# Attention scores of the differential branch: 64-row matmuls in pairs, in blocks of 1024 keys

## The chip, the core and the metric

The kernel runs on one core of a Trainium2 chip. The metric is the time of the whole program on the device, in microseconds (us). Single instructions are given in microseconds or nanoseconds. A program's runs agree within about 0.2%, which is some 7 us here.

## What is computed

One encoder layer over two sequences of 512 and 2048 tokens. Its second branch is differential attention: 4 heads, and in each head two score maps `i` with queries and keys of 64 channels of their own, and one set of values of 128 channels:

```
s = jnp.einsum('ibhqd,ibhkd->ibhqk', qblk, kh) + bias      # i: the two maps, d = 64
p = jax.nn.softmax(s, axis=-1)
a = p[0] - lam * p[1]
return jnp.einsum('bhqk,bhkv->bhqv', a, vh)
```

`bias` is ALiBi, minus a slope times the distance of query and key. The kernel keeps queries and keys as a high part and a low part (`fp32r`), and computes a score as high query times high key, plus high query times low key, plus low query times high key.

## The kernel before

The program is a row of phases (projection, the two directions of gated linear attention, differential attention, cross attention, merge). The change is in the differential phase, `phase_diff`, and in `Ahead`, which holds its keys, queries and bias table and loads the first of them during the phase ahead. Each engine has a program of its own there; semaphores order them.

The work goes by **turns** `t`. A turn `n` is one tile of 128 queries of one head against all its keys. Four turns (one block of 512 queries) are a **group**; the 4 short heads have one group each (16 short turns, 512 keys), the 4 long heads four groups each (64 long turns, 2048 keys). In turn `t` the engines do:

- TensorE: `scores` of turn `t` (names `n`), and for the group that ended before, five turns late (`LAG`, names `o`), `transposes` of the mixed map `a` by a multiplication with the identity, and `values`. A long turn has 4 chunks of 512 keys: in each 4 score matmuls, 4 transposes and one values multiplication, which the compiler issues as two matmul instructions. The first turn of each group opens it (`opens`): there the scores go ahead of the transposes, since these wait for `near_done`, VectorE's mixing of the group before; this turn has `sum_squares` besides, and the next one `spread_scale`.
- VectorE: `bias_max` adds the bias to the scores in PSUM, writes them to `p` in SBUF and keeps the row maximum; then `maximum`, and `combine` (the mix `a` of turn `t - 1`, near half). Once a group it has `normalise` and `scale_output` as well, behind the second chunk.
- ScalarE, in this order: copy of the first transposed unit (`evacuate(o, 0)`, to `aT`), exponential of map 0 of turn `t - 1` over all its keys, `evacuate(o, 1)`, exponential of map 1, `evacuate` 2 and 3.
- GpSimd: the far half of the mix. SyncE: all loads and stores, in one queue.

The scores have two PSUM buffers, `s_ps[:, chunk % 2]`, each with one bank of 512 scores per map. Keys of a head stand in four slots of 512 keys: on the 64 upper partitions the high part, on the 64 lower ones the low part. The high queries stand on both halves, so one matmul of 128 rows gives high times high plus high times low (L1609); the second, L1610, has the low queries above and zeros below (`Ahead.zero`). That is two matmuls of 128 rows for a map and 512 keys.

A slot is loaded again when the last turn of the head that used it has its scores of that chunk (`load_k` waits for `scores_done`), by 4 DMAs of 64 partitions.

Of the kernel before, what the change touches and what calls it, by code (L numbers as in the profile page):

```python
# [8 lines left out]
ALU = mybir.AluOpType  # L9
# [108 lines left out]
class Ahead:  # L118
# [3 lines left out]
    KS = TMAX // KC  # L122

    def __init__(self, nc, ctx, featT, featT_lo, alibi_dram):
        m = Mem(nc, ctx, "ahead")
        self.table = m.sb("table", [P, 2 * self.TMAX - P], side="right")
        self.k = m.sb("k", [P, self.KS, 2, self.KC], FP32R, side="right")
# [3 lines left out]
        self.table_in, self.zeroed = m.sem("table_in"), m.sem("zeroed")  # L131
# [4 lines left out]
    def zero(self, pool):  # L136
        pool.memset(self.q_low[self.HD:, :, :, :].bitcast(FP32), 0.0).then_inc(self.zeroed, 1)

    def load_k(self, sp, s, h, cols):
        HD = self.HD  # L140
        for i in range(2):
            for half, dram, first_block in ((0, self.featT, DK_BLOCK), (1, self.featT_lo, DK_BLOCK - DQ_BLOCK)):
                sp.dma_start(self.k[HD * half:HD * (half + 1), s, i].bitcast(FP32), dram[first_block + h, HD * i:HD * (i + 1), cols]).then_inc(self.k_in[s], 16)

    def load_q(self, sp, b, h, tok):
        HD = self.HD
        for i in range(2):
            rows_of = slice(HD * i, HD * (i + 1))
            for half in range(2):
                sp.dma_start(self.q_high[HD * half:HD * (half + 1), b, i].bitcast(FP32), self.featT[DQ_BLOCK + h, rows_of, tok]).then_inc(self.q_in[b], 16)  # L150
            sp.dma_start(self.q_low[0:HD, b, i].bitcast(FP32), self.featT_lo[h, rows_of, tok]).then_inc(self.q_in[b], 16)
# [997 lines left out]
def phase_gla_backward(nc, used, h, early, ahead, ident, v_dram, o_dram, qb_dram, kb_dram, decb_dram, gain_dram, item_hi, item_lo, hT_hi, hT_lo, w_zg, zg):  # L1149

    with ExitStack() as ctx:
# [50 lines left out]
        def _(sp):  # L1202
# [28 lines left out]
            for n in range(N):  # L1231
# [10 lines left out]
                if n == N // 2 + 2:  # L1242
                    ahead.load_k(sp, 0, 0, slice(0, CH))
# [8 lines left out]
        @block.gpsimd  # L1252
        def _(pool):
            for u in range(dense.count):
                dense.low(pool, u)
                if u == dense.count // 2:
                    pool.wait_ge(dense.lo_split, u + 1)
                    ahead.zero(pool)
                    pool.wait_ge(ahead.zeroed, 1)
# [123 lines left out]
def phase_diff(nc, used, ahead, front, ident, v_dram, lambda_dram, gain_dram, zg, item_hi, item_lo):  # L1383

    with ExitStack() as ctx:
        m = Mem(nc, ctx, "diff")
        HD, G, LAG, TMAX, KC, SLOTS = 64, 4, 5, max(SEQS), 512, 3

# [8 lines left out]
        KS = TMAX // KC  # L1397
        keys = [(n, c) for n, (_, T, _) in enumerate(heads) for c in range(T // KC)]
# [16 lines left out]
        mx = m.sb("mx", [P, SLOTS, 2, TMAX // KC])  # L1415
# [6 lines left out]
        s_ps = m.ps("s_ps", [P, 2, 2, KC])  # L1422
# [38 lines left out]
        class Turn:  # L1461

            def __init__(self, t):
# [3 lines left out]
                if self.live:  # L1467
# [3 lines left out]
                    self.units = self.T // KC  # L1471
                    self.c0 = chunks_before[self.g] + self.j * self.units
# [22 lines left out]
        def _(sp):  # L1495
            def load_k(n):
                head, c = keys[n]
                first, T, h = heads[head]
                s, cols = n % KS, slice(first + c * KC, first + (c + 1) * KC)
                if n >= KS:  # L1500
                    old, oc = keys[n - KS]
                    sp.wait_ge(scores_done, chunks_before[first_group[old + 1]] - heads[old][1] // KC + oc + 1)
                ahead.load_k(sp, s, h, cols)

            def load_q(g):
                head, t0 = groups[g]
                b, h = g % 2, heads[head][2]
                if g >= 2:
                    sp.wait_ge(scores_done, chunks_before[g - 1])
# [26 lines left out]
            load_k(2)  # L1536
            load_k(3)
# [57 lines left out]
        def _(pe):  # L1595
            pe.wait_ge(ahead.zeroed, 1)

            def scores(n, c):
                chunk = n.c0 + c
                key, b = keys.index((n.head, c)), n.g % 2  # L1600
                if n.opens_group and n.j == 0 and c == 0:
                    pe.wait_ge(q_in[b], 96 * (n.g // 2 + 1))
                if n.opens_head:
                    pe.wait_ge(k_in[key % KS], 64 * (key // KS + 1))
                if chunk >= 2:
                    pe.wait_ge(biased, 2 * chunk - 2)
# [4 lines left out]
                done.then_inc(scores_done, 1)  # L1611
# [37 lines left out]
            for t in range(LAST + 1):  # L1649
# [77 lines left out]
        def _(dve):  # L1727
# [9 lines left out]
            def bias_max(n, c):  # L1737
# [8 lines left out]
                start = TMAX - P - n.tile * P + c * KC  # L1746
                for i in range(2):
                    dve.tensor_tensor_reduce(out=p[:, n.slot, i, c * KC:(c + 1) * KC], in0=s_ps[:, (n.c0 + c) % 2, i],  # L1748
                                             in1=table[:, start:start + KC], scale=1.0, scalar=-3.0e38, op0=ALU.add, op1=ALU.max,
                                             accum_out=mx[:, n.slot, i, c:c + 1]).then_inc(biased, 1)  # L1750

            def maximum(n):
                if n.n >= SLOTS:
                    dve.wait_ge(p_ready, 2 * (n.n - SLOTS) + 2)
                dve.wait_ge(biased, 2 * (n.c0 + n.units))
# [710 lines left out]
```

## Time and profile before

| | |
|---|---|
| median of 3 runs | 3430.58 us (3430.36 to 3437.41) |
| the profiled execution, its own time | 3429.18 us |
| its span in the trace | 3427.3 us |
| TensorE busy, of the span | 3292.8 us, 96% |
| VectorE, ScalarE, GpSimd busy | 59%, 39%, 36% |
| the differential phase | about 2043 to 2745 us |

An engine's busy share is a mean over all phases. TensorE's durations overlap, because matmuls are pipelined: what a matmul costs there is the distance of its start from the next one's. PEld is TensorE's load of the stationary operand, which runs beside the matmul ahead of it. The trace names VectorE's instruction of `bias_max` CUSTOM_DVE_ANT_0, and its read of the maximum DVE_READ_ACCUMULATOR2_ANT.

### The profile page before, as it was taken

The page shows a single profiled execution, that of the slowest core. Times are in us where ns is not written, and L with a number is a line of the kernel's source. Part 1 is how long each engine was busy: PE and PEld are TensorE (multiplying, and loading weights), DVE is VectorE, ACT ScalarE, POOL GpSimd, SP SyncE. Part 2 cuts the span into 40 slices and gives each one's busy share as a digit, 9 for nine tenths or more (in the row PEclk, how much of TensorE's full clock was granted, in tenths as well). Part 3 has the DMA queues.
Part 4 walks back from the last instruction along what each step waited for, and adds up shares of the span by engine and source line. Part 5 has one row for each costly group of instructions (what it writes and reads, how often), then busy time and mean ns, then how long its engine had stood idle before and what let it go on. Part 6 is the DMA issues. An engine that isn't in the chain of part 4 may idle for free. (4 is left out here: it accounts for less than half of the span.)

```text
span 3427.3 us, 50692 instructions
## 1 busy us (share of the span) xinstructions
PE 3292.8 (96%) x18872; PEld 2560.2 (75%) x18872; DVE 2014.2 (59%) x4689; ACT 1325.2 (39%) x2165; POOL 1220.0 (36%) x511
## 2 busy tenths in 40 slices
PE   7999999999999999999999987999999978999998
PEld 6888888877877777777777764666666556888887
DVE  3222312227556655665658788888888656556654
ACT  3111111113433433343333335676666555233322
POOL 3322313343333333333333335777777533000000
PEclk9999999999999999999999999999999999999999
DMA  6545544555454544544348964221221256666562
GB/s 212 181 157 182 169 154 163 183 200 177 141 175 132 188 142 127 185 140 137 121 164 287 331 215 138 59 75 48 73 71 38 99 209 240 224 233 227 185 215 77
DMA packets 317906, 554.88 MB, mean 162 GB/s; under 512 B 35421, under 2 KB 114525, under 8 KB 317662
## 3 DMA queue, kind: packets, MB, share of 16 engines
q1 hardware_dynamic: 266510, 471.26, 42.5%
q10 hardware_dynamic: 51152, 80.38, 6.4%
q8 instruction: 151, 2.47, 0.3%
q14 instruction: 93, 0.76, 0.1%
HBM read 382.03 MB, written 169.50 MB: 161 GB/s over the span
## 5 line engine op out<-in xcount | busy, mean ns | idle before, releaser
L731 POOL TENSOR_TENSOR glaf_w_lo<-early_raw,glaf_w_hi 128x1024 fp32r<-128x1024 f32 x140 | 346.3, 2474 | 661.6 <-ACT glaf_w_hi L705 661.6
L760 PE MATMUL glaf_dense_acc<-h_hi,glaf_w_hi 128*128 128x512 f32 x1120 | 451.7, 403 | 4.1 <-ACT glaf_dense_out L714 4.1
L760 PE MATMUL glaf_dense_acc<-h_lo,glaf_w_hi 128*128 128x512 f32 x1120 | 439.3, 392 | 0.0
L760 PE MATMUL glaf_dense_acc<-h_hi,glaf_w_lo 128*128 128x512 f32 x1120 | 436.9, 391 | 0.0
L1748 DVE CUSTOM_DVE_ANT_0 front_p<-diff_s_ps,ahead_table 128x512 f32<-128x512 f32 x544 | 346.7, 686 | 58.0 <-PE diff_s_ps L1610 56.7
L514 POOL TENSOR_TENSOR proj_w_lo<-early_raw,proj_w_hi 128x1024 fp32r<-128x1024 f32 x84 | 204.5, 2437 | 479.2 <-DVE proj_w_hi L476 479.2
L1571 POOL TENSOR_SCALAR front_p<-front_p,diff_ratio 128x1024 f32<-128x1024 f32 (+1 forms) x80 | 270.4, 3379 | 178.3 <-DVE diff_ratio L1768 178.3
L1691 ACT ACTIVATE front_p<-front_p,diff_neg_max 128x2048 f32<-128x2048 f32 (+1 forms) x160 | 278.9, 1744 | 9.9 <-DVE diff_neg_max L1758 9.9
L1634 PE MATMUL diff_oT_ps<-diff_aT,diff_v 128*128 128x512 f32 x544 | 274.9, 606 | 6.1 <-ACT diff_aT L1685 6.1
L1609 PE MATMUL diff_s_ps<-ahead_k,ahead_q_high 128*128 128x512 f32 x544 | 246.3, 453 | 19.0 <-DVE diff_mx L1748 9.9
L201 PE MATMUL proj_acc<-h_hi,proj_w_hi 128*128 128x512 f32 x672 | 262.8, 391 | 0.0
L203 PE MATMUL proj_acc<-h_hi,proj_w_lo 128*128 128x512 f32 x672 | 261.6, 389 | 0.0
L202 PE MATMUL proj_acc<-h_lo,proj_w_hi 128*128 128x512 f32 x672 | 261.5, 389 | 0.0
L760 PEld LDWEIGHTS glaf_dense_acc<-h_hi,glaf_w_hi 128*128 128x128 f32 x1120 | 211.7, 189 | 52.6 <-issue 7.9
L760 PEld LDWEIGHTS glaf_dense_acc<-h_hi,glaf_w_lo 128*128 128x128 f32 x1120 | 211.1, 188 | 45.7
L1138 DVE COPY_PREDICATED glaf_att<-glaf_picked,glaf_att_ps 128x256 f32<-128x256 int32 x280 | 146.9, 525 | 165.2 <-PE glaf_att_ps L902 158.3
L760 PEld LDWEIGHTS glaf_dense_acc<-h_lo,glaf_w_hi 128*128 128x128 f32 x1120 | 212.0, 189 | 40.1
L1685 ACT ACTIVATE diff_aT<-diff_t_ps 128x512 f32<-128x512 f32 x272 | 159.7, 595 | 179.0 <-PE diff_t_ps L1623 178.9
L1623 PEld LDWEIGHTS diff_t_ps<-all_ident,diff_a 128*128 128x128 f32 x1088 | 134.4, 142 | 123.0 <-issue 96.4
L1610 PE MATMUL diff_s_ps<-ahead_k,ahead_q_low 128*128 128x512 f32 x544 | 218.1, 401 | 0.0
L393 ACT ACTIVATE proj_out<-proj_acc 128x512 f32<-128x512 f32 (+1 forms) x93 | 55.7, 599 | 411.7 <-PE proj_acc L203 394.3
L476 DVE CAST proj_w_hi<-early_raw 128x1024 fp32r<-128x1024 f32 x84 | 59.6, 715 | 251.0 <-PE proj_acc L203 251.0
(216 smaller groups left out, 7186.0 us busy)
## 6 DMA issues: line engine op xcount, KB each, us to landing
early_raw<-in_w_zg SPq DMA_DIRECT2D x180, 512.0 KB, 4.9
early_raw<-in_w_stream SPq DMA_DIRECT2D x80, 512.0 KB, 3.7
scratch_zg<-glaf_dense_out SPq DMA_DIRECT2D x140, 256.0 KB, 2.3
items_raw<-in_w_br SPq DMA_DIRECT2D x120, 256.0 KB, 3.0
merge_gate<-scratch_zg SPq DMA_DIRECT2D x120, 256.0 KB, 3.1
scratch_featT<-proj_out ACTq DMA_DIRECT2D x80, 256.0 KB, 2.3
items_br_hi<-scratch_item_hi SPq DMA_DIRECT2D x60, 256.0 KB, 5.8
items_br_lo<-scratch_item_lo SPq DMA_DIRECT2D x60, 256.0 KB, 6.7
```

The source lines that it names most:

```text
L201: pe.matmul(out, a_hi, b_hi, start=first, stop=False)
L202: pe.matmul(out, a_hi, b_lo, start=False, stop=False)
L203: return pe.matmul(out, a_lo, b_hi, start=False, stop=last)
L514: pool.tensor_tensor(lo, raw_of(n), hi, ALU.subtract).then_inc(lo_split, 1)
L731: pool.tensor_tensor(self.w_lo[:, s], self.raw[:, u % self.RAW], self.w_hi[:, s], ALU.subtract).then_inc(self.lo_split, 1)
L760: done = pe.matmul(self.acc[:, u % self.banks], a, x, start=i == 0, stop=i == self.PER - 1)
L1571: pool.tensor_scalar(p[:, o.slot, 1, half], p[:, o.slot, 1, half], ratio[:, o.slot:o.slot + 1], None, ALU.mult).then_inc(far_scaled, 1)
L1609: pe.matmul(s_ps[:, chunk % 2, i], q_high[:, b, i, cols], k[:, key % KS, i], start=True, stop=False)
L1610: done = pe.matmul(s_ps[:, chunk % 2, i], q_low[:, b, i, cols], k[:, key % KS, i], start=False, stop=True)
L1634: pe.matmul(oT_ps[:, :], v[:, o.head % 2, kt], aT[:, unit % 2], start=kt == 0, stop=kt == o.nk - 1).then_inc(values_done, 1)
L1691: act.activation(p[:, o.slot, i, 0:o.T], p[:, o.slot, i, 0:o.T], ACT.Exp, bias=neg_max[:, o.slot, i:i + 1], scale=SLOPES[o.h], accum_out=s ...
L1748: dve.tensor_tensor_reduce(out=p[:, n.slot, i, c * KC:(c + 1) * KC], in0=s_ps[:, (n.c0 + c) % 2, i], in1=table[:, start:start + KC], scale ...
```

## The change

1. The two key parts no longer share the 128 rows. In long heads the 64 upper rows hold (high and low part of) the first 512 keys of a block of 1024 (`WIDE`), the 64 lower rows the second 512 (`part`). Queries, high and low, stand on both halves. A map and 1024 keys take three pairs of 64-row matmuls, where they took four matmuls of 128 rows.
2. In short heads the two halves hold the two maps (`short_scores`).
3. A PSUM buffer is now a map with 1024 keys, and the unit that `scores_done` and `biased` count is one map with up to 1024 keys. `bias_max` has one instruction of 1024 columns in place of two of 512. A short turn writes a half of both buffers, and waits until both maps of the turn before have been read.
4. The order on TensorE: both maps of 1024 keys directly behind each other (`both_maps`), twice in a long turn.
5. Two key slots (`KS`) of 1024 keys in place of four of 512, loaded by 8 DMAs each in long heads. Queries take 8 DMAs where they took 6. The zeros go, and so does GpSimd's write of them.

```diff
-    KS = TMAX // KC
+    KS = 2
-        self.k = m.sb("k", [P, self.KS, 2, self.KC], FP32R, side="right")
+        self.k = m.sb("k", [P, self.KS, 2, 2, self.KC], FP32R, side="right")
...
+                half = i if part is None else part
+                sp.dma_start(self.k[HD * half:HD * (half + 1), s, low, i].bitcast(FP32), dram[first_block + h, HD * i:HD * (i + 1), cols]).then_inc(self.k_in[s], 16)
...
+                    sp.wait_ge(scores_done, scores_before[first_group[old + 1]] - score_units(heads[old][1]) + 2 * oc + 2)
+                for part in range(chunks_of(head)):
+                    start = first + c * WIDE + part * KC
+                    ahead.load_k(sp, s, h, slice(start, start + KC), part if chunks_of(head) > 1 else None)
...
-                for i in range(2):
-                    pe.matmul(s_ps[:, chunk % 2, i], q_high[:, b, i, cols], k[:, key % KS, i], start=True, stop=False)
-                    done = pe.matmul(s_ps[:, chunk % 2, i], q_low[:, b, i, cols], k[:, key % KS, i], start=False, stop=True)
+                if unit >= 2:
+                    pe.wait_ge(biased, unit - 1)
...
+                for step, (queries_of, low) in enumerate(((q_high, 0), (q_high, 1), (q_low, 0))):
+                    for part in parts:
+                        on = slice(HD * part, HD * (part + 1))
+                        done = pe.matmul(s_ps[:, i, part], queries_of[on, b, i, cols], k[on, key % KS, low, i], start=step == 0, stop=step == 2)
+                done.then_inc(scores_done, 1)
+
+            def short_scores(n):
...
+                if n.c0:
+                    pe.wait_ge(biased, n.c0)
...
+            def both_maps(n, wide, units):
+                if wide == 0 and units == 2:
+                    short_scores(n)
+                else:
+                    for c in range(2 * wide, min(2 * wide + 2, units)):
+                        scores(n, c)
...
                 if opens:
-                    for c in range(min(2, nu)):
-                        scores(n, c)
-                for c in range(2):
-                    if c < ku:
-                        transposes(o, c)
-                    if c < nu and not opens:
-                        scores(n, c)
+                    both_maps(n, 0, nu)
+                for c in range(min(2, ku)):
+                    transposes(o, c)
+                if not opens:
+                    both_maps(n, 0, nu)
...
-                for c in range(max(ku, nu - 2)):
-                    if c < ku:
-                        values(o, c)
+                for c in range(min(2, ku)):
+                    values(o, c)
                     if c + 2 < ku:
                         transposes(o, c + 2)
-                    if c + 2 < nu:
-                        scores(n, c + 2)
+                both_maps(n, 1, nu)
+                for c in range(2, ku):
+                    values(o, c)
```

TensorE's order in a long turn, before, from its first transposes (L1623) on; L1609 and L1610 are the score matmuls with high and low queries, L1634 is `values`:

```order
L1623 MATMUL diff_t_ps<-all_ident,diff_a 128x128 x4
L1609 MATMUL diff_s_ps<-ahead_k,ahead_q_high 128x512
L1610 MATMUL diff_s_ps<-ahead_k,ahead_q_low 128x512
L1609 MATMUL diff_s_ps<-ahead_k,ahead_q_high 128x512
L1610 MATMUL diff_s_ps<-ahead_k,ahead_q_low 128x512
L1634 MATMUL diff_oT_ps<-diff_aT,diff_v 128x512
L1623 MATMUL diff_t_ps<-all_ident,diff_a 128x128 x4
```

These are the second chunk of such a turn, its first `values` and the third chunk's transposes: scores stood between any two groups of transposes. The same engine over a whole long turn now, where L1657 are the transposes, L1621 the scores and L1668 `values`:

```order
L1657 MATMUL diff_t_ps<-all_ident,diff_a 128x128 x8
L1621 MATMUL diff_s_ps<-ahead_k,ahead_q_high 128x512 x4
L1621 MATMUL diff_s_ps<-ahead_k,ahead_q_low 128x512 x2
L1621 MATMUL diff_s_ps<-ahead_k,ahead_q_high 128x512 x4
L1621 MATMUL diff_s_ps<-ahead_k,ahead_q_low 128x512 x2
L1668 MATMUL diff_oT_ps<-diff_aT,diff_v 128x512
L1657 MATMUL diff_t_ps<-all_ident,diff_a 128x128 x4
L1668 MATMUL diff_oT_ps<-diff_aT,diff_v 128x512
L1657 MATMUL diff_t_ps<-all_ident,diff_a 128x128 x4
```

Twelve score matmuls of 64 rows stand together, and there are two such blocks in a turn, with the other work of 128 rows between them; the first and the second `values` now have only transposes between them.

SyncE's queue at the change to the next long head, where its keys are loaded. Before:

```order
L143 DMA ahead_k<-scratch_featT 64x512 [waits diff_scores_done]
L143 DMA ahead_k<-scratch_featT_lo 64x512
L143 DMA ahead_k<-scratch_featT 64x512
L143 DMA ahead_k<-scratch_featT_lo 64x512
L143 DMA ahead_k<-scratch_featT 64x512 [waits diff_scores_done]
```

and now:

```order
L142 DMA ahead_k<-scratch_featT 64x512 [waits diff_scores_done]
L142 DMA ahead_k<-scratch_featT_lo 64x512
L142 DMA ahead_k<-scratch_featT 64x512
L142 DMA ahead_k<-scratch_featT_lo 64x512
L142 DMA ahead_k<-scratch_featT 64x512
L142 DMA ahead_k<-scratch_featT_lo 64x512
L142 DMA ahead_k<-scratch_featT 64x512
L142 DMA ahead_k<-scratch_featT_lo 64x512
L142 DMA ahead_k<-scratch_featT 64x512 [waits diff_scores_done]
```

Four loads stood behind one wait, and the new head's first score waited for these four; now there are eight, and it waits for eight.

## Rows read from the trace of the kernel before

**Rows 1.** Busy us of each engine in two stretches, granted clock, DMA share, GB/s.

```profile
2043.00:2065.00 22.00, 16.09 (x40) 9.90 (x41) 14.66 (x56) 10.96 (x27) 9.91 (x11) 0.60 0.80 246
2107.00:2700.00 593.00, 583.82 (x2598) 393.15 (x2598) 524.92 (x1562) 405.03 (x537) 427.08 (x157) 0.99 0.20 59
```

**Rows 2.** Waits of TensorE, 2107 to 2700 us: in total, times, longest.

```profile
PE diff_s_ps L1609 <- DVE diff_mx L1748: 6.7, 6, 2.9
```

**Rows 3.** TensorE in one long turn: start, duration, line, count.

```profile
2505.37 0.60 PE L1623 MATMUL diff_t_ps<-all_ident,diff_a 128*128 128x128 f32 x4
...
2506.05 0.40 PE L1610 MATMUL diff_s_ps<-ahead_k,ahead_q_low 128*128 128x512 f32 x1
2506.28 0.40 PE L1609 MATMUL diff_s_ps<-ahead_k,ahead_q_high 128*128 128x512 f32 x1
...
2506.74 0.60 PE L1623 MATMUL diff_t_ps<-all_ident,diff_a 128*128 128x128 f32 x4
...
2508.12 1.02 PE L1634 MATMUL diff_oT_ps<-diff_aT,diff_v 128*128 128x512 f32 x2
...
2508.98 0.60 PE L1623 MATMUL diff_t_ps<-all_ident,diff_a 128*128 128x128 f32 x4
...
2514.28 0.60 PE L1623 MATMUL diff_t_ps<-all_ident,diff_a 128*128 128x128 f32 x4
```

**Rows 4.** TensorE in the phase ahead, around 64-row matmuls (64\*128 is rows\*columns).

```profile
1775.72 0.39 PE L760 MATMUL glab_dense_acc<-h_lo,glab_w_hi 128*128 128x512 f32 x1
1776.03 0.72 PE L1281 MATMUL glab_o_ps<-glab_state,glab_qb 64*128 64x128 f32 x8
1776.68 0.66 PE L1285 MATMUL glab_d_ps<-glab_v,glab_kb 128*64 128x128 f32 x8
```

**Rows 5.** Those 64-row matmuls: durations in ns, least, median, most.

```profile
L1281 PE MATMUL glab_o_ps<-glab_state,glab_qb x160: 272/272/373, 1776.0 to 2022.9; 64*128 64x128 f32 x160
```

**Rows 6.** All engines around the opening turn of a group.

```profile
2485.37 0.16 DVE L1757 TENSOR_REDUCE diff_neg_max<-diff_mx 128x2 f32<-128x8 f32 x1
...
2486.16 1.28 DVE L1771 SCALAR_TENSOR_TENSOR diff_a<-front_p,diff_ratio 128x1024 f32<-128x1024 f32 x1
...
2487.50 1.09 PE L1623 MATMUL diff_t_ps<-all_ident,diff_a 128*128 128x128 f32 x8
...
2488.19 0.60 ACT L1685 ACTIVATE diff_aT<-diff_t_ps 128x512 f32<-128x512 f32 x1 [1.25 <-PE diff_t_ps L1623]
...
2488.68 1.99 ACT L1691 ACTIVATE front_p<-front_p,diff_neg_max 128x2048 f32<-128x2048 f32 x1
...
2490.67 0.58 ACT L1685 ACTIVATE diff_aT<-diff_t_ps 128x512 f32<-128x512 f32 x1
...
2491.57 1.02 PE L1634 MATMUL diff_oT_ps<-diff_aT,diff_v 128*128 128x512 f32 x2
```

**Rows 7.** VectorE: the score instruction, one directly behind another.

```profile
2504.41 0.68 DVE L1748 CUSTOM_DVE_ANT_0 front_p<-diff_s_ps,ahead_table 128x512 f32<-128x512 f32 x1
...
2505.02 0.68 DVE L1748 CUSTOM_DVE_ANT_0 front_p<-diff_s_ps,ahead_table 128x512 f32<-128x512 f32 x1
```

**Rows 8.** SyncE's key loads at a change of head, and TensorE just ahead of them.

```profile
2392.02 0.60 PE L1623 MATMUL diff_t_ps<-all_ident,diff_a 128*128 128x128 f32 x4
...
2393.16 0.39 PE L1610 MATMUL diff_s_ps<-ahead_k,ahead_q_low 128*128 128x512 f32 x1
```

**Rows 9.** The same loads in SyncE's queue: first and eighth of sixteen.

```profile
2393.58 0.45 SPq L143 DMA_DIRECT2D ahead_k<-scratch_featT  x1
...
2397.91 0.60 SPq L143 DMA_DIRECT2D ahead_k<-scratch_featT_lo  x1
```

**Rows 10.** Key loads by tensor: count, KB each, median us from issue to landing.

```profile
ahead_k<-scratch_featT_lo SPq DMA_DIRECT2D x40, 128.0 KB, 2.9
```

**Rows 11.** TensorE in a short turn, at the beginning of the phase.

```profile
2052.85 0.63 PE L1610 MATMUL diff_s_ps<-ahead_k,ahead_q_low 128*128 128x512 f32 x1
2053.28 0.63 PE L1609 MATMUL diff_s_ps<-ahead_k,ahead_q_high 128*128 128x512 f32 x1
```

More of the change, by code:

```diff
@@ L1395, in phase_diff, with score_units, chunks_of, loads_until @@
         chunks_before = [G * sum(units[:i]) for i in range(NG + 1)]
-        KS = TMAX // KC
-        keys = [(n, c) for n, (_, T, _) in enumerate(heads) for c in range(T // KC)]
+        def score_units(T):
+            return 2 * -(-T // WIDE)
+        scores_before = [G * sum(score_units(heads[n][1]) for n, _ in groups[:i]) for i in range(NG + 1)]
+        KS = ahead.KS
+        keys = [(n, c) for n, (_, T, _) in enumerate(heads) for c in range(-(-T // WIDE))]
+        def chunks_of(head):
+            return min(heads[head][1], WIDE) // KC
+        def loads_until(n):
+            return 4 * sum(chunks_of(head) for head, _ in keys[n % KS:n + 1:KS])
         k, q_high, q_low, table = ahead.k, ahead.q_high, ahead.q_low, ahead.table
@@ L1595, in _ @@
         def _(pe):
-            pe.wait_ge(ahead.zeroed, 1)
             def scores(n, c):
[L1599 to L1602, printed above, removed]
+                unit, b = n.c0 + c, n.g % 2
+                wide, i = divmod(c, 2)
+                if n.opens_group and c == 0:
+                    pe.wait_ge(q_in[b], 128 * (n.g // 2 + 1))
@@ new lines, in scores @@
+                if unit >= 2:
+                    pe.wait_ge(biased, unit - 1)
+                cols = slice(n.j * P, (n.j + 1) * P)
+                parts = range(n.width // KC)
+                key = keys.index((n.head, wide))
+                if n.opens_head and i == 0:
+                    pe.wait_ge(k_in[key % KS], 16 * loads_until(key))
+                for step, (queries_of, low) in enumerate(((q_high, 0), (q_high, 1), (q_low, 0))):
+                    for part in parts:
+                        on = slice(HD * part, HD * (part + 1))
+                        done = pe.matmul(s_ps[:, i, part], queries_of[on, b, i, cols], k[on, key % KS, low, i], start=step == 0, stop=step == 2)
@@ L1607, in scores @@
                 cols = slice(n.j * P, (n.j + 1) * P)
-                for i in range(2):
-                    pe.matmul(s_ps[:, chunk % 2, i], q_high[:, b, i, cols], k[:, key % KS, i], start=True, stop=False)
-                    done = pe.matmul(s_ps[:, chunk % 2, i], q_low[:, b, i, cols], k[:, key % KS, i], start=False, stop=True)
-                done.then_inc(scores_done, 1)
+                for step, (queries_of, low) in enumerate(((q_high, 0), (q_high, 1), (q_low, 0))):
+                    for i in range(2):
+                        on = slice(HD * i, HD * (i + 1))
+                        done = pe.matmul(s_ps[:, i, 0], queries_of[on, b, i, cols], k[on, key % KS, low, i], start=step == 0, stop=step == 2)
+                        if step == 2:
+                            done.then_inc(scores_done, 1)
@@ L1745, in bias_max @@
                 dve.wait_ge(scores_done, n.c0 + c + 1)
[L1746 to L1750, printed above, removed]
+                wide, i = divmod(c, 2)
+                start = TMAX - P - n.tile * P + wide * WIDE
+                dve.tensor_tensor_reduce(out=p[:, n.slot, i, wide * WIDE:wide * WIDE + n.width],
+                                         in0=s_ps[:, i].rearrange("p a c -> p (a c)")[:, 0:n.width],
+                                         in1=table[:, start:start + n.width], scale=1.0, scalar=-3.0e38, op0=ALU.add, op1=ALU.max,
+                                         accum_out=mx[:, n.slot, i, wide:wide + 1]).then_inc(biased, 1)
             def maximum(n):
@@ L1754, in maximum @@
                     dve.wait_ge(p_ready, 2 * (n.n - SLOTS) + 2)
[L1755 removed]
+                dve.wait_ge(biased, n.c0 + n.units)
                 step = Chain(dve, max_steps, 2 * n.n)
[L1757 removed]
+                step(dve.tensor_reduce(neg_max[:, n.slot], mx[:, n.slot, :, 0:n.units // 2], AXX, ALU.max))
                 dve.tensor_scalar(neg_max[:, n.slot], neg_max[:, n.slot], -SLOPES[n.h], None, ALU.mult).then_inc(max_steps, 1)
```

46 lines of the change are left out of this document (19 added, 27 removed).

## The prediction

> **What bounds the kernel now.** I read the busy times by stretch first, then TensorE's waits, then single turns. In the long part of the phase, 2107 to 2700 us, TensorE is busy for 583.8 of 593 us at full clock, VectorE for 525, ScalarE 405, GpSimd 427 [rows 1]. TensorE's largest wait there, for VectorE, is 6.7 us in six times [rows 2]. So the long turns go at TensorE's pace, with VectorE next, and every tenth of a microsecond in a long turn counts 64 times, while a faster VectorE by itself gives nothing. One long turn runs from 2505.37 to 2514.28, that is 8.91 us [rows 3]. Its parts by the distance of starts: a score matmul 0.23 (2506.05 to 2506.28), so four 0.93; four transposes and four scores together 1.37 (2505.37 to 2506.74), so four transposes 0.44; one `values`, two instructions, 0.86 (2508.12 to 2508.98) [rows 3]. Four times 0.44 + 0.93 + 0.86 is 8.9: no gap is left in the turn, and no price is paid for going from one kind of work to another.
>
> **The score matmuls.** A long turn has 16 now, 3.73 us. It gets 24 of 64 rows. What they cost hangs on whether the two of a pair run at the same time. The phase ahead has such a case: eight instructions of 64 rows, on the two row halves in turn [rows 4]. They start at 1776.03 and span 0.72; the shortest takes 0.27 [rows 5], so the last starts at 1776.48. The first is recorded with up to 0.37, 0.10 longer than the rest [rows 5], which is its wait for its weights: it truly starts at 1776.13. Eight instructions in three steps from 1776.13 to 1776.48, if they go in pairs, make a step of 0.12, and a single instruction of the same 128 columns costs 0.11 (a quarter of the 0.44). A pair costs what one costs. Twelve pairs of 512 columns: 2.80 us, 0.93 less.
>
> **The change of tiling.** The same rows show its price. The last dense matmul of 128 rows starts at 1775.72 and is worth 0.23; the 64-row ones truly start at 1776.13: 0.41 apart, so 0.18 to 0.19 are lost. Out of them: last start 1776.48, the next kind at 1776.68 and 0.10 for its weights, 0.30 in all where a step is 0.11: 0.19 to 0.20 lost [rows 4, 5]. TensorE runs empty and then loads weights with nothing beside it. A long turn has two score blocks, so four such changes, 0.78 us. Net a long turn takes 8.91 - 0.93 + 0.78 = 8.76, a gain of only 0.15 to 0.16. The Trainium skill ("TensorEngine Tiling (Array Packing)", "Key Properties") says that a change of tiling mode drains TensorE, and by that rule the trace agrees; the same page's "Theoretical Speedup" has up to 2x for row tiling, and by this alone, with no price for the change, the sum would be 64 times 0.93, 60 us less.
>
> **VectorE.** Two instructions of 512 columns cost 0.61 each (2504.41 to 2505.02) [rows 7]. One of 1024 isn't in the trace: at most 1.28, as VectorE's mix of 1024 columns [rows 6], and below 1.22, two times 0.61, if a fixed part is saved. I take 1.2. VectorE so gives back a little and stays below TensorE. The buffers: unit 2 of a turn needs unit 0 read, some 4 us ahead; covered. If that cover goes, each late tenth is paid in every turn.
>
> **The opening turn of a group.** Here the new order meets two waits. First: the transposes need VectorE's mix. In the turn ahead the last score pair starts at 8.76 - 1.72 (two `values`) - 0.20 - 0.23 = 6.6, is seen by VectorE 0.42 later (as SyncE sees scores, 2393.16 to 2393.58) [rows 8, 9]; VectorE then ends the last two units at 6.3 + 2.4 = 8.7, and from its maximum to the end of the mix it needs 2.07 (2485.37 to 2487.44) [rows 6]: 10.8, or 2.1 into the opening turn. TensorE wants the transposes at 0.19 + 1.40 + 0.20 = 1.8. Today they follow the mix by 0.06 too (2487.44, 2487.50), a wait of the same kind; I count 0.2 more. Second: ScalarE copies unit 0, does one exponential of 2 us, and only then copies unit 1. Today the copy of unit 1 starts 3.17 us behind the first transposes and ends at 3.75; TensorE comes to the second `values` at 4.07 [rows 6]. Of these 4.07, 0.93 are scores that now stand elsewhere: it comes at 3.14, and waits 0.65. In the other turns both score blocks' work keeps 3.95 between them, just enough. A group: 4 times -0.155, +0.2, +0.65 is +0.2; 15 full groups +3 us.
>
> **Key loads.** At a change of long head the first score now needs eight loads where it needed four. They start when the last turn has its first two units: 0.87 + 0.19 + 5 times 0.233 + 0.42 = 2.65 us into it (today 1.56: 2392.02 to 2393.58) [rows 8, 9]. The eighth issues 4.33 later [rows 9] and lands 2.9 behind that [rows 10]: 9.9. The turn wants them at 8.95: 0.95 late, of which 0.4 is then not waited ahead of the transposes. Three changes of head: +2 us. At the first long head the second slot waits for the last short turn, and its 7.2 us meet a use some 5 us on: +2 us. The two more query DMAs and the zeros that GpSimd no longer writes lie in idle queues; nothing.
>
> **Short turns.** They no longer have a second score buffer: TensorE starts only when VectorE has read both maps of the turn before. At the beginning the clock is granted at 0.60 [rows 1], mostly its lower level, 1.2 GHz, and a score step is 0.43 (2052.85 to 2053.28) [rows 11]: three steps 1.3 and a latency of 0.4 to 0.6 are 1.8, against VectorE's own 1.2 to 1.3 between two turns' scores. I take 0.5 for six turns, +3 us; nothing at full clock (0 to 8 for all 16 turns).
>
> **Sum.** +3 + 2 + 2 + 3 = +10, on the profiled execution's 3429.2: 3439. The median of the runs shown is 1.4 us above that execution; I forecast 3440 us.
>
> **The rivals.**
> Faster: the switch costs less here. The rows for it are of other matmuls (full fp32 of 128 columns on the 64-row side); nothing shows it behind a 64-row matmul of 512 columns. At 0.10 a turn gains 0.38 more, 64 turns 24 us, of which ScalarE's copy of unit 1 and the opening turns take some 4 back: 3420. It decides from about 0.155 downward (10 us over 256 changes).
> A pair costs more than one: both halves stream 512 columns, write two banks and need two weight loads. At a third above one, 0.31, 768 pairs cost 60 us more, less the 5 of waits that this hides: 3495. The rows with 0.12 to 0.11 speak against. The Trainium skill ("TensorE: Matmul & The Clock Gate", "Measured speedup vs the span model") has 3.07x for four row tiles of 512 columns; its shortfall is of that size.
> The change doesn't do what it says: the halves run one after the other. Then 12 further steps of 0.23 a turn, 64 turns, 179 us: about 3615. The 64-row rows speak against it clearly.
> Between forecast and the first rival: the opening turn's waits are smaller than walked, 0.2 in place of 0.85, and the loads in time: 3427 to 3433, no change that can be told.
>
> **Numbers.** The forecast's own case, 3432 to 3456: 0.53, a quarter of it within the bound. Cheaper switches, 3410 to 3426: 0.25. The small waits, 3426 to 3433: 0.09. Dearer pairs: 0.09. One after the other: 0.04. Within 0.2% is 3424 to 3437, about what a measurement tells from no change. So faster 0.26, same 0.22, slower 0.52. The range for 8 in 10 is 3417 to 3462.
>
> **What would show it.** Right: two score starts under 0.02 apart, a pair every 0.23; 0.4 us between the last start of a score block and the true start of what follows; a long turn of 8.75; opening turns where the second `values` waits for ScalarE, 0.65; one wait for keys at each head. Wrong: if a plain turn is below 8.5, the switch was mis-sized; if above 9.2, the pairs.

## The result

| | before | changed |
|---|---|---|
| median | 3436.10 us (3430.36 to 3438.77, 5 runs) | 3454.06 us (3449.17 to 3456.24, 5 runs) |
| profiled execution, its span | 3429.18, 3427.3 us | 3456.24, 3454.4 us |

The ratio is 1.0053, 95% interval 1.0042 to 1.0063: slower by 18 us. The two profiled executions lie 27 us apart, since that of before was a quick one and that of the changed kernel a slow one. So I compare the differential phase from the start of its first score to the start of its last `values`: 692.0 and 688.0 us in two profiles of the kernel before, 704.2 and 704.5 in two of the changed one. By the means that is 14.4 us of the 18; the other 3.6 lie outside the phase.

### The profile page after: what moved, and what is told of

It reads as the page before. It is cut to its first block and busy times, and to the rows that moved or that the text cites. A ratio compares the mean times of both kernels' runs of the same rounds, so it can differ in the third digit from the quotient of the medians.

```text
span 3454.4 us, 51298 instructions
## 1 busy us (share of the span) xinstructions
PE 3296.3 (95%) x19416; PEld 2517.7 (73%) x19416; DVE 1993.8 (58%) x4177; ACT 1324.1 (38%) x2165; POOL 1215.5 (35%) x510
## 5 line engine op out<-in xcount | busy, mean ns | idle before, releaser
L1780 DVE CUSTOM_DVE_ANT_0 front_p<-diff_s_ps,ahead_table 128x1024 f32<-128x1024 f32 (+1 forms) x288 | 323.4, 1160 | 89.8 <-PE diff_s_ps L1621 78.6
L1668 PE MATMUL diff_oT_ps<-diff_aT,diff_v 128*128 128x512 f32 x544 | 286.7, 628 | 13.1 <-ACT diff_aT L1717 13.1
L1657 PEld LDWEIGHTS diff_t_ps<-all_ident,diff_a 128*128 128x128 f32 x1088 | 132.2, 143 | 121.7 <-issue 94.4
L201 PE MATMUL merge_acc<-items_br_hi,items_w_hi 128*128 128x512 f32 x480 | 188.6, 393 | 8.4 <-PEq L1886 6.0
L1621 PE MATMUL diff_s_ps<-ahead_k,ahead_q_high 64*128 64x512 f32 x1024 | 176.2, 421 | 13.6 <-DVE diff_mx L1780 7.9
```

Of the source, the lines that this page charges most:

```text
L201: pe.matmul(out, a_hi, b_hi, start=first, stop=False)
L1621: done = pe.matmul(s_ps[:, i, part], queries_of[on, b, i, cols], k[on, key % KS, low, i], start=step == 0, stop=step == 2)
L1668: pe.matmul(oT_ps[:, :], v[:, o.head % 2, kt], aT[:, unit % 2], start=kt == 0, stop=kt == o.nk - 1).then_inc(values_done, 1)
L1780: dve.tensor_tensor_reduce(out=p[:, n.slot, i, wide * WIDE:wide * WIDE + n.width], in0=s_ps[:, i].rearrange("p a c -> p (a c)")[:, 0:n.width],
```

## The profile after

The stretches that answer to [rows 1], the first two counted from this execution's first score (us in the stretch, busy us of PE, PEld, DVE, ACT, POOL, granted clock, DMA share, GB/s):

```profile
2055.60:2075.60 20.00, 11.68 (x41) 6.26 (x42) 13.90 (x52) 8.75 (x22) 7.74 (x8) 0.50 0.84 248
2075.60:2115.60 40.00, 33.34 (x142) 18.48 (x141) 33.40 (x118) 23.60 (x57) 21.97 (x22) 0.86 0.56 151
2107.00:2700.00 593.00, 562.79 (x3031) 336.87 (x3030) 495.78 (x1054) 394.16 (x532) 416.31 (x159) 0.99 0.24 70
```

The same 20 and 40 us behind the first score in the kernel before:

```profile
2043.20:2063.20 20.00, 14.27 (x35) 8.51 (x35) 14.48 (x55) 9.25 (x23) 8.54 (x10) 0.59 0.78 245
2063.20:2103.20 40.00, 31.51 (x131) 20.21 (x130) 34.59 (x124) 25.66 (x60) 23.03 (x24) 0.95 0.52 151
```

The granted clock is lower in both stretches of the changed kernel, 0.50 (all of it at 1.2 GHz) and 0.86.

In the long part every engine is less busy than in [rows 1], so nothing new is the bound by its work; TensorE is nearly always at full clock (0.99) and sits idle for 30 us instead of 9. (The phase began 12 us later in this profile; a stretch moved by as much, 2119.4 to 2712.4, has 563.48 us of PE, much the same.) TensorE's waits there, which answer to [rows 2] (us in total, times, longest):

```profile
PE diff_t_ps L1657 <- DVE diff_a L1804: 8.9, 16, 2.0
PE diff_s_ps L1621 <- DVE diff_mx L1780: 7.9, 11, 3.1
PE diff_oT_ps L1668 <- ACT diff_aT L1717: 7.7, 14, 0.9
PE diff_s_ps L1621 <- DMA ahead_k<-scratch_featT_lo: 5.5, 7, 2.3
```

Three of the four are those of the prediction: transposes for the mix, `values` for ScalarE's copy, scores for the keys. A plain long turn, which answers to [rows 3] (start, duration, line, count):

```profile
2526.70 1.04 PE L1657 MATMUL diff_t_ps<-all_ident,diff_a 128*128 128x128 f32 x8
2527.67 0.74 PE L1621 MATMUL diff_s_ps<-ahead_k,ahead_q_high 64*128 64x512 f32 x4
2528.25 0.40 PE L1621 MATMUL diff_s_ps<-ahead_k,ahead_q_low 64*128 64x512 f32 x2
2528.48 0.63 PE L1621 MATMUL diff_s_ps<-ahead_k,ahead_q_high 64*128 64x512 f32 x4
2528.95 0.39 PE L1621 MATMUL diff_s_ps<-ahead_k,ahead_q_low 64*128 64x512 f32 x2
2529.27 0.70 PE L1668 MATMUL diff_oT_ps<-diff_aT,diff_v 128*128 128x512 f32 x1
...
2535.46 1.04 PE L1657 MATMUL diff_t_ps<-all_ident,diff_a 128*128 128x128 f32 x8
```

The turn takes 8.76 us (2526.70 to 2535.46), as forecast to the hundredth. The two of a pair start 3 to 4 ns apart. The low queries' pairs start 0.70 apart for three steps (2528.25 to 2528.95), 0.23 to 0.24 a pair. The first `values` is recorded with 0.70 where the low pairs have 0.39 to 0.40 and such a `values` elsewhere 0.59: it waits 0.10 for its weights and truly starts at 2529.37, 0.42 behind the last pair's start.

The opening turn of a group, all that the two waits hang on:

```profile
2506.27 0.74 PE L1621 MATMUL diff_s_ps<-ahead_k,ahead_q_high 64*128 64x512 f32 x4
...
2507.03 1.28 DVE L1804 SCALAR_TENSOR_TENSOR diff_a<-front_p,diff_ratio 128x1024 f32<-128x1024 f32 x1
...
2507.55 0.39 PE L1621 MATMUL diff_s_ps<-ahead_k,ahead_q_low 64*128 64x512 f32 x2
...
2508.37 1.09 PE L1657 MATMUL diff_t_ps<-all_ident,diff_a 128*128 128x128 f32 x8 [0.44 <-DVE diff_a L1804]
2509.07 0.60 ACT L1717 ACTIVATE diff_aT<-diff_t_ps 128x512 f32<-128x512 f32 x1 [1.43 <-PE diff_t_ps L1657]
...
2509.56 2.00 ACT L1723 ACTIVATE front_p<-front_p,diff_neg_max 128x2048 f32<-128x2048 f32 x1
2510.12 1.10 PE L1668 MATMUL diff_oT_ps<-diff_aT,diff_v 128*128 128x512 f32 x2
...
2511.06 0.60 PE L1657 MATMUL diff_t_ps<-all_ident,diff_a 128*128 128x128 f32 x4
...
2511.55 0.58 ACT L1717 ACTIVATE diff_aT<-diff_t_ps 128x512 f32<-128x512 f32 x1
...
2512.18 1.13 PE L1668 MATMUL diff_oT_ps<-diff_aT,diff_v 128*128 128x512 f32 x2 [0.53 <-ACT diff_aT L1717]
```

VectorE's mix ends at 2508.31, the transposes follow 0.06 behind; they could have come 0.43 behind the last pair, at 2507.98, so 0.39 is lost. In the kernel before, the last score ahead of this place stands here:

```profile
2487.10 0.40 PE L1610 MATMUL diff_s_ps<-ahead_k,ahead_q_low 128*128 128x512 f32 x1
```

and the transposes came at 2487.50 [rows 6], 0.40 behind it where a step is 0.23. So 0.17 was lost there already, and 0.22 is new.

The copy of unit 1 stands behind an exponential of 2 us and ends at 2512.13. The trace gives the second `values` a wait of 0.53. By the distance of starts more is lost: 1.12 from the transposes ahead of it (2511.06 to 2512.18), where a plain turn has 0.44:

```profile
2530.23 0.60 PE L1657 MATMUL diff_t_ps<-all_ident,diff_a 128*128 128x128 f32 x4
2530.67 1.02 PE L1668 MATMUL diff_oT_ps<-diff_aT,diff_v 128*128 128x512 f32 x2
```

That is 0.68. Together 0.22 and 0.68, less 4 x 0.155 of shorter turns, make 0.28. The groups show 0.30: 38.02 us from one group's sum of squares to the next, 37.72 before.

VectorE's score instruction in the long part, which answers to [rows 7]:

```profile
L1780 DVE CUSTOM_DVE_ANT_0 front_p<-diff_s_ps,ahead_table 128x1024 f32<-128x1024 f32 x245 | 289.7, 1219 | 75.8 <-PE diff_s_ps L1621 75.7
```

By distance it costs 1.14 (2508.24 to 2509.38 in the opening turn), against two of 0.61.

A change of long head. SyncE's queue, answering to [rows 9] (first, eighth, ninth and sixteenth of the loads):

```profile
2413.38 0.45 SPq L142 DMA_DIRECT2D ahead_k<-scratch_featT  x1
...
2417.71 0.60 SPq L142 DMA_DIRECT2D ahead_k<-scratch_featT_lo  x1
2418.35 0.59 SPq L142 DMA_DIRECT2D ahead_k<-scratch_featT  x1
...
2422.82 1.12 SPq L142 DMA_DIRECT2D ahead_k<-scratch_featT_lo  x1
```

and TensorE's two score blocks of the turn that needs them:

```profile
2420.80 0.74 PE L1621 MATMUL diff_s_ps<-ahead_k,ahead_q_high 64*128 64x512 f32 x4 [0.27 <-DMA ahead_k<-scratch_featT_lo]
...
2426.36 0.74 PE L1621 MATMUL diff_s_ps<-ahead_k,ahead_q_high 64*128 64x512 f32 x4 [1.10 <-DMA ahead_k<-scratch_featT_lo]
```

There are two waits at a head. The bigger one is for the second slot, whose loads have stood in the queue behind the first eight; the last of them leaves at 2422.82 only. Short turns at the beginning, answering to [rows 11]:

```profile
2058.73 1.22 PE L1636 MATMUL diff_s_ps<-ahead_k,ahead_q_high 64*128 64x512 f32 x4 [1.49 <-DVE diff_mx L1780]
...
2061.88 1.22 PE L1636 MATMUL diff_s_ps<-ahead_k,ahead_q_high 64*128 64x512 f32 x4 [1.51 <-DVE diff_mx L1780]
```

A turn takes 3.15 us here, and TensorE is idle for half of it.

## The experiments

In each table of numbers, "phase" is start of the first score to start of the last `values` and "group" the distance of two sums of squares in the long part, both from the one profiled execution. The medians of before are those of runs beside the kernel on the same chip.

| kernel | time, before | ratio, 95% | phase | group |
|---|---|---|---|---|
| before again | 3436.31, 3435.19 | 1.0006 (0.9996 to 1.0016) | 688.0 | 37.72 |
| changed again | 3452.30, 3435.71 | 1.0049 (1.0036 to 1.0063) | 704.5 | 38.03 |
| 128 rows, new order | 3452.76, 3435.71 | 1.0050 (1.0037 to 1.0064) | 704.5 | 38.48 |
| four score blocks | 3474.74, 3435.71 | 1.0121 (1.0104 to 1.0137) | 726.6 | 39.43 |
| copy first | 3443.56, 3435.71 | 1.0031 (1.0019 to 1.0043) | 693.3 | 37.40 |
| loads by map | 3444.19, 3435.19 | 1.0029 (1.0020 to 1.0039) | 696.2 | 38.03 |
| short turns, two buffers | 3448.53, 3435.19 | 1.0039 (1.0024 to 1.0055) | 701.3 | 38.0 |
| the three, squares moved too | 3436.77, 3435.19 | 1.0005 (0.9996 to 1.0014) | 688.7 | 37.77 |
| the three repairs | 3434.63, 3435.13 | 0.9996 (0.9988 to 1.0004) | 686.6 | 37.41 |
| before, copy first | 3432.33, 3435.13 | 0.9991 (0.9982 to 1.0000) | 689.3 | 37.73 |
| half the squares | 3431.36, 3431.84 | 0.9997 (0.9988 to 1.0006) | 683.3 | 37.40 |
| the same with 128 rows | 3434.06, 3431.84 | 1.0005 (0.9997 to 1.0014) | 689.3 | 37.84 |

**Both kernels again**, without an edit, for the spread of the phase.

> The changed kernel once more, without an edit, to tell what repeats. [...] Theory B (loads and the missing zero write slow the phase ahead too): the phase starts at 2055 us again, with the same 3.3 us wait for glab_total. Total 3450 to 3456.

> The kernel before, without an edit, for a second trace of it. Theory A (what differs ahead of the phase are half-clock stretches that fall differently in each execution): its phase 692 us again with groups of 37.7, and a start of the phase anywhere from 2043 to 2052 us. Theory B (the changed kernel slows the phase ahead): start at 2043 again. Ratio 1.000.

The phase repeats within 0.3 us in the changed kernel and within 4 in the kernel before. It began at 2046.7 us in the changed kernel's second profile, where the first had 2055.6, so theory B's late start did not repeat. Single runs differ by more than the 0.2% given at the beginning: 3429.60 to 3445.45 in this series of the kernel before.

The 4 us have a place. The group from the fourth to the fifth sum of squares goes at a lower granted clock in one profile of the kernel before and not in the other:

| kernel | this group, us | granted clock in it |
|---|---|---|
| before, two profiles | 40.93, 37.71 | 0.92, 1.00 |
| changed, two profiles | 40.55, 40.59 | 0.92, 0.92 |
| 128 rows, new order | 38.48 | 1.00 |
| loads by map | 38.03 | 1.00 |

A stretch at 1.2 GHz in this group costs 2.5 to 3.2 us, and the same kernel has it in one execution and not in another. A difference of that size in a single profile's phase is therefore no effect of an edit by itself.

**128 rows in the new order.** Everything of the change but the pairs:

```diff
-                for step, (queries_of, low) in enumerate(((q_high, 0), (q_high, 1), (q_low, 0))):
-                    for part in parts:
...
+                for part in parts:
+                    pe.matmul(s_ps[:, i, part], q_high[:, b, i, cols], k[:, key % KS, part, i], start=True, stop=False)
+                    done = pe.matmul(s_ps[:, i, part], q_low[:, b, i, cols], k[:, key % KS, part, i], start=False, stop=True)
```

> The new order, the new buffers of 1024 keys and the 8 key loads, but scores by matmuls of 128 rows as before: no change of tiling, 16 score matmuls in a long turn. Theory A (pairing gains 0.93 and the four changes of tiling take 0.8 of it, the rest of the loss is the order, the buffers and the loads): a plain long turn of 8.91 us again (8.76 with pairs), the second values of the opening turn still 0.65 us late, a group of 38.3 to 38.5, head changes 1 to 2 us longer, total about that of the changed kernel, 3450 to 3458. Rival (the tiling itself is what slows the phase, the order costs nothing): a group of 37.7, total as before, 3431 to 3438.

The plain turn is 8.90 (2481.18 to 2490.08), the group 0.46 longer than with pairs, and the time is the same 3453 us. So the loss against the kernel before is there without any 64-row matmul, as theory A had it. The pairs' gain in the groups, 13 or 14 times 0.46, some 6 us, is lost at the beginning: up to the fifth sum of squares this kernel takes 140.3 us, with pairs 146.7 and 146.8. Of these 6.4 us, 2.1 are the group of the table above (40.55 at 0.92, 38.48 at 1.00). Its first 20 and the next 40 us:

```profile
2051.00:2071.00 20.00, 15.09 (x31) 8.57 (x32) 14.86 (x55) 9.23 (x23) 7.78 (x9) 0.50 0.87 256
2071.00:2111.00 40.00, 32.31 (x135) 20.08 (x133) 35.57 (x125) 25.64 (x61) 24.35 (x25) 0.98 0.48 140
```

The first stretch runs at 0.50 as with pairs, but the next at 0.98 and not 0.86.

**Four score blocks in a turn** in place of two, one map each, so four more changes of tiling and nothing else to compute:

```diff
-                for c in range(min(2, ku)):
-                    transposes(o, c)
-                if not opens:
-                    both_maps(n, 0, nu)
+                for c in range(2):
+                    if c < ku:
+                        transposes(o, c)
...
+                        scores(n, c)
```

> The changed kernel with its two score blocks of a plain long turn split into four, other work of 128 rows between them as before the change: four more changes of tiling in a plain turn, two more in an opening one, same matmuls. Theory A (each change costs 0.20 us: 0.10 until TensorE is empty, 0.10 for weights loaded with nothing beside): a plain turn of 9.55, the late second values of the opening turn gone (a score block stands ahead of it), a group of 40.0 to 40.2, total 3484 to 3490. Rival (only the first change in a turn costs, or half of it hides): a plain turn below 9.2, a group below 39, total below 3470.

A plain turn, from its first transposes to the next turn's:

```profile
2496.67 0.60 PE L1657 MATMUL diff_t_ps<-all_ident,diff_a 128*128 128x128 f32 x4
2497.20 0.73 PE L1621 MATMUL diff_s_ps<-ahead_k,ahead_q_high 64*128 64x512 f32 x4
2497.78 0.39 PE L1621 MATMUL diff_s_ps<-ahead_k,ahead_q_low 64*128 64x512 f32 x2
2498.10 0.66 PE L1657 MATMUL diff_t_ps<-all_ident,diff_a 128*128 128x128 f32 x4
...
2506.17 0.38 PE L1657 MATMUL diff_t_ps<-all_ident,diff_a 128*128 128x128 f32 x2
```

9.50 us, 0.74 more: 0.185 for each change of tiling, by the distance of starts. The group was expected at 40.1 and is 39.43: The expectation took the wait for ScalarE's copy in the opening turn as gone. With scores between the `values` that for the mix is gone as well, which I had left out.

**ScalarE's copy of unit 1 ahead of the first exponential:**

```diff
-                if e:
-                    exponentials(e, 0)
                 if ku > 1:
                     evacuate(o, 1)
                 if e:
+                    exponentials(e, 0)
                     exponentials(e, 1)
```

> The changed kernel with ScalarE's copy of transposed unit 1 ahead of the first exponential in place of behind it. Theory A (in the opening turn the second values waits 0.65 us for this copy): that wait goes, a group of 37.3 to 37.5, total 8 to 10 us below the changed kernel, 3443 to 3447. Rival (the wait only moves: exponentials end later, VectorE's mix with them, and the next group's transposes wait more): a group of 38.0 or more, total 3452 or more.

The group falls by 0.62, nearly the 0.68 that the distances gave, and the phase by 11 us. **The same edit in the kernel before:**

> The kernel before, with one edit: ScalarE copies unit 1 of the output ahead of its first exponential. Theory A: the long wait for this copy exists only in the new order, where no scores stand between the transposes and the second values (0.93 us of scores stood there, rows of before: the copy ended 3.75 behind the first transposes, the values came at 4.07). So the edit gives the kernel before nothing: groups at 37.7 to 37.9, ratio 0.999 to 1.001 or slightly above, since the copy now may hold up the exponentials. Rival B: the copy late behind the exponential costs the kernel before as much as the changed one; then groups fall by 0.6 to 37.1, the phase by 8 us, ratio 0.997 to 0.998.

The group stays at 37.73, and a gain of 3 us in the median has an interval that reaches to none. The long wait belongs to the new order, in which no scores stand between the transposes and the second `values`.

**Keys loaded and awaited map by map**, so that a first score needs four loads again:

```diff
-                    pe.wait_ge(k_in[key % KS], 16 * loads_until(key))
+                    pe.wait_ge(k_in[2 * (key % KS) + i], 16 * loads_until(key))
```

> The changed kernel with a semaphore of its own for each map's keys: the four loads of map 0 first, as soon as the slot's map 0 is read, and map 0's scores wait for these alone. Theory A (the changed kernel's three head changes wait 1 to 2 us for eight loads): head changes of 38.0, as other groups, at most 0.3 more; phase 4 to 5 us below 704. Rival (the late loads are hidden by the later wait for VectorE's mix): phase 702 or more.

The groups at the head changes go from 39.07, 39.95 and 39.15 to 38.02, 38.39 and 38.03: 3.7 us. The part up to the fifth sum of squares is 4.3 us shorter, but of that only 1.4 lie in the stretch with the wait at the first long head (21.90 to 20.54 between the second and third sum). Another 2.5 are the group of the table above, where no key wait stands and only the clock differs; whether the edit brought that isn't shown. So of the 8.2 us by which the phase falls, 5.1 stand where keys were waited for; I had forecast 4.

**Two score buffers in turn for the short turns:**

```diff
-                if n.c0:
-                    pe.wait_ge(biased, n.c0)
+                if n.n >= 2:
+                    pe.wait_ge(biased, n.c0 - 2)
```

> The changed kernel with short turns that write the two halves of a PSUM buffer in turn, so that a turn's scores no longer wait for VectorE to read the turn before. Theory A (the single buffer costs 0.5 to 0.65 us in each of the first turns at half clock, little after): the first five turns 2.6 us apart again on VectorE, phase 3 to 5 us below 704. Rival (short turns hang on the exponentials and copies of ScalarE): phase 702 or more.

3 us of the phase come back.

**The three together, and the sum of squares moved ahead of the transposes**, to fill TensorE's wait for the mix:

> The changed kernel with all repairs together: the copy ahead of the exponential, loads by map, two buffers in short turns, and in opening turns the sum of squares ahead of the transposes, which fills the 0.5 us that these wait for VectorE's mix. Theory A: a group of 36.9 (four turns of 8.76, 0.86 and 0.90), the phase 677 to 682 us, total 3426 to 3432, faster than the kernel before by 0.1 to 0.3%. Rival (with these waits gone VectorE or ScalarE becomes the bound): a group of 37.3 or more, phase 686 or more.

The group is 37.77, not 36.9. TensorE's waits in this kernel, 2107 to 2700:

```profile
PE diff_oT_ps L1670 <- ACT diff_aT L1721: 12.1, 29, 1.3
PE diff_s_ps L1622 <- DVE diff_mx L1783: 8.0, 11, 3.1
PE diff_t_ps L1659 <- DVE diff_a L1807: 1.4, 2, 1.0
```

The wait for the mix is gone and that for ScalarE's copies has come twice a group in its place.

**The three without the squares:**

> The changed kernel with three repairs together: ScalarE copies unit 1 ahead of its first exponential (as e3_copy_first), the key loads wait and are waited for map by map (as e4_loads_by_map), the short turns have two score buffers in turn (as e5_short_two_buffers). Unlike in e6_all_four VectorE's sum of squares stays where the changed kernel has it. Theory A (each repair takes away a wait of its own, and what spoiled the sum in e6_all_four was the moved sum of squares): groups at 37.4 us as in e3_copy_first (37.72 before), groups at head changes at 37.8 or below, the phase 704.3 - 13 x 0.62 - 3.2 - 3 = 690 or some us less, the time 3430 to 3437, ratio to the kernel before 0.998 to 1.000. Rival B (the repairs are in each other's way whatever VectorE does with its squares): groups of 37.7 or more, as in e6_all_four, ratio 1.0005 or above. Rival C (the copy's gain in e3_copy_first was an accident of that execution): groups at 38.0, ratio 1.003.

The group is 37.41, and 37.41 to 37.75 at the changes of head, as theory A had it. Savings of 11.1, 8.2 and 3.1 us alone make 17.8 together. The time is that of the kernel before.

**Half of the squares ahead of the transposes:**

```diff
+                early = G // 2 if g is not None and ku > 1 and nu else 0
+                if early:
+                    sum_squares(g, 0, early)
```

> e7_three_repairs with one edit: in the opening turn TensorE sums the squares of two of the group's four row blocks ahead of the transposes and the other two behind them (e6_all_four had all four ahead, e7_three_repairs none). In e7_three_repairs TensorE still waits 5.7 us in 12 opening turns for VectorE's mix, 0.48 each; the four column sums take 0.93, so two of them fill 0.47. The cover of the first copy shrinks from 0.93 to 0.47; in the changed kernel the copy ended at 2509.67 and the first values started at 2510.12, so 0.45 was to spare. Theory A (wait and cover can both be met by half): groups at 37.41 - 0.40 = 37.0 us, no wait above 0.1 in an opening turn, phase 681, ratio to the kernel before 0.997 to 0.999. Rival B (what is filled ahead of the transposes comes back as a wait for the copy): groups at 37.4 or above, ratio 0.9996.

It came out as rival B had it: the group stays at 37.40. TensorE and then ScalarE in its opening turn:

```profile
2484.01 0.61 PE L1679 MATMUL diff_n_ps<-diff_ones,diff_sq 128*128 128x1 f32 x4
2484.52 1.09 PE L1659 MATMUL diff_t_ps<-all_ident,diff_a 128*128 128x128 f32 x8
...
2490.81 0.70 PE L1670 MATMUL diff_oT_ps<-diff_aT,diff_v 128*128 128x512 f32 x1 [0.43 <-ACT diff_aT L1724]
```

```profile
2485.22 1.09 ACT L1724 ACTIVATE diff_aT<-diff_t_ps 128x512 f32<-128x512 f32 x2 [1.44 <-PE diff_t_ps L1659]
2486.19 2.01 ACT L1730 ACTIVATE front_p<-front_p,diff_neg_max 128x2048 f32<-128x2048 f32 x1
...
2488.17 2.00 ACT L1730 ACTIVATE front_p<-front_p,diff_neg_max 128x2048 f32<-128x2048 f32 x1
...
2490.16 1.08 ACT L1724 ACTIVATE diff_aT<-diff_t_ps 128x512 f32<-128x512 f32 x2
```

The third `values` comes 6.29 behind the transposes. In the kernel without this edit the same two stand here:

```profile
2495.23 1.09 PE L1659 MATMUL diff_t_ps<-all_ident,diff_a 128*128 128x128 f32 x8 [0.45 <-DVE diff_a L1805]
...
2501.51 0.70 PE L1670 MATMUL diff_oT_ps<-diff_aT,diff_v 128*128 128x512 f32 x1
```

6.28. From the mix to the third `values` runs one chain: transposes, two copies, two exponentials of 2 us, the next copy. Without the edit it decided the third `values` already: the last score pair stands at 2501.01, and the `values` 0.50 behind it where 0.32 is usual (2528.95 to 2529.27). So filling TensorE's wait at the head of the chain only moves it to the chain's end. A copy of unit 2 between the two exponentials might cut it; that wasn't tried.

**The same with 128 rows**, to have the pairs' worth with the repairs in place (the edit is that of the second experiment):

> e9_half_the_squares with the score matmuls of 128 rows in place of the pairs (full rows of keys, zeros in the lower half of the low queries, as in e1_128_rows_new_order); order, buffers and repairs are those of e9_half_the_squares. It says what the pairs are worth with all else equal. Theory A (the pairs' own gain is 0.155 a plain turn as in the traces, 8.91 against 8.76, and is no longer hidden by waits): groups 0.62 longer than those of e9_half_the_squares, 37.6; the phase 64 x 0.155 = 10 us longer, ratio to the kernel before 1.000 to 1.002. Rival B (in the short turns the full rows keep TensorE busier, so that less half clock takes the 10 us back): groups 0.6 longer, but the phase within 4 us of e9_half_the_squares.

The group is 0.44 longer, not 0.62; the phase 6.0 longer. TensorE's wait for ScalarE's copies between 2160 and 2640 us is 2.0 us with 128 rows,

```profile
PE diff_oT_ps L1674 <- ACT diff_aT L1728: 2.0, 12, 0.2
```

and 5.2 with pairs:

```profile
PE diff_oT_ps L1670 <- ACT diff_aT L1724: 5.2, 12, 0.4
```

0.27 a group: the chain takes back a good part of what the pairs give. The medians are 2.7 us apart, with ratios whose intervals overlap.

## Why the forecast came out

Forecast 3440, measured 3454 beside 3436 before: the sign and the range held, the size was +10 and is +18. Some 5 us of the distance from 3440 to 3454 are in the base alone: 3430.6 was the median of the three runs of before that were known, 3436.1 is that of five. By its steps:

- **Pairs.** Right. Two 64-row matmuls cost what one of 128 rows does: 0.23 to 0.24 a pair against 0.23. The Trainium skill ("TensorE: Matmul & The Clock Gate", "Measured speedup vs the span model") measures a shortfall for four row tiles; with the two of this kernel the trace shows none, and the rival that drew on it fell.
- **Change of tiling.** Right: 0.42 from the last pair's start, 0.185 for each change by the kernel with four blocks, forecast 0.19 to 0.20. The Trainium skill ("TensorEngine Tiling (Array Packing)", "Key Properties") has the drain; the trace agrees.
- **Plain long turn.** 8.76, as forecast.
- **VectorE.** 1.14 where I took 1.2; it decided nothing.
- **Opening turn.** Both waits are there. That for the mix costs 0.22 more than before, forecast 0.2; that for the copy 0.68 by distance, forecast 0.65. Group +0.30, forecast +0.2.
- **Key loads.** The step that failed: I walked the first eight loads of a head and took the second slot as covered. Its loads stand in the same queue behind them, and TensorE waits again, 1.10 after 0.27. "Three changes of head: +2 us" measured 3.8 by the groups there. At the first long head the wait was 2.35, forecast 2. Loading by map takes back 5.1 of this and 8.2 us of the phase in all, where I had 4.
- **Short turns.** The wait is there: 3.15 us a turn against 2.52 to 2.59 before (the distance of VectorE's first score instructions), 0.6 where I took 0.5. The second buffer gives 3 us back, as forecast. The sum used the clock of before; the granted clock was 0.50 and 0.86 in the two stretches, where it had been 0.59 and 0.95. What of the loss is the clock's isn't separated.
- **Not in the sum at all.** 3.6 us lie outside the phase. The times of the profiled executions, less their phase, leave 2737.2, 2747.8 and 2743.1 us in the three of the old order and 2741.4 to 2752.0, mean 2746.7, in the eleven of the new one. These ranges overlap, and the difference of the means, 4 us, is smaller than that between two profiles of the kernel before, so it may be no effect of the change. Only the first loads and the zeros that GpSimd wrote are edits there; the two kernels that write the zeros again leave 2748.3 and 2741.4. I found no cause. It stays open.

Where the 14.4 us of the phase lie, by the mean of two profiles of each kernel:

| stretch | forecast | measured |
|---|---|---|
| first score to the second sum of squares (short turns) | +3 | +2.4 |
| second to third sum (first long head) | +2 | +2.7 |
| third to fourth sum | 0 | -0.8 |
| fourth to fifth sum (the group with a lower clock in three of the four profiles) | 0 | +1.3 |
| the next 13 groups, without what is added at heads | +3 for 15 | +3.9 |
| three changes of head | +2 | +3.8 |
| the last two groups | 0 | +1.0 |

So the term that was mis-sized most is the changes of head, by 2 us. The rest of the missing 8 is 3.6 us outside the phase and single microseconds in several places. The prediction had no term for these; that they stayed small enough for the range was luck.

## What to carry to other kernels

A pair of 64-row tiles saves only what is left after the switches: two matmul steps saved a block (0.47 us) less two changes of tiling (0.39) was worth 0.08, so make the blocks long before packing rows. And walk every wait that the new order uncovers to the end of its chain: work moved together to save switches had hidden a copy, a mix and a queue of loads, and these cost more than the pairs gave. Where a buffer is halved or a load made bigger, follow the last request in the queue, not the first.

## What the runs showed that was not expected

The granted clock at the beginning of the phase differs from kernel to kernel, and it costs time. In the short turns of the changed kernel TensorE sat idle 1.5 of 3.15 us. From 20 to 60 us behind the first score the clock was 0.86 in both profiles of the changed kernel, 0.95 and 0.94 in those of the kernel before, and 0.98 with 128-row matmuls in the changed order. That looks like a price of packing, but pairs and the single buffer with only ScalarE's copy moved had 0.95 there. Nor does it follow how busy TensorE is: in the first 20 us the 128-row kernel was busy for 15.09 at 0.50, the kernel before for 14.27 at 0.59. What sets it isn't shown. With the repairs in place, the packed and the unpacked kernel took the same time up to the fifth sum of squares (136.8 and 136.6).

And a wait that is filled needn't be a gain: half of the squares took TensorE's 0.48 for the mix away completely, and 0.43 came back 6 us later, because the chain behind the mix ran through ScalarE the whole time.
